# Third attention layer: transposing the probabilities by DMA in place of TensorE

### What does this kernel compute?

```python
def odd_mixer(y, w_in, w_out, rel_table):
    B, S, _ = y.shape
    proj = y @ w_in
    q, k, v = jnp.split(proj, (C_DIM, 2 * C_DIM), axis=-1)
    ...
    rel = jnp.arange(CHUNK)[:, None] + pad - jnp.arange(band)[None, :]
    idx = jnp.clip(rel, -REL_CLIP, REL_CLIP) + REL_CLIP
    bias = rel_table[:, idx]
    o = chunk_band_attention(q, k, v, C_PREV_CHUNKS, bias, None)
    return o.reshape(B, S, C_DIM) @ w_out

def chunk_band_attention(...):
        ...
        s = jnp.einsum('bqhgd,bjhd->bhgqj', q_c, k_c).astype(F32) * scale
        s = s + bias.reshape(Hkv, G, CHUNK, band).astype(F32)
        s = jnp.where(valid, s, -jnp.inf)
        p = jax.nn.softmax(s, axis=-1)
        o = jnp.einsum('bhgqj,bjhd->bqhgd', p.astype(v.dtype), v_c)
```

### What does the change do?

In slot i VectorE now also splits the scaled probabilities of slot i-1, 32-bit numbers seen as pairs of 16-bit words, into a plane of low words and a plane of high words. ScalarE issues one transposing DMA for each of the two heads on these planes, and in the slot two later joins the transposed planes again to 32-bit numbers. The TensorE transposes go, and the value products come one slot later. The slots after step 192 are spaced anew, and a 29th is added. The buffers of the planes lie in places that are otherwise unused in this stage.

```diff
-SLOTS = {84 + 16 * i // 3 if i < 21 else 196 + 28 * (i - 21) // 6: i for i in range(28)}
+SLOTS = {84 + 16 * i // 3 if i < 21 else 196 + 4 * (i - 21): i for i in range(29)}
...
         def slot_pe(pe, i):
 
-            u = i - 2
-            if 0 <= u < STEPS:
-                w = blocks_of(u)[3]
-                pe.wait_ge(w_normed, u + 1)
-                if u >= 1:
-                    pe.wait_ge(w_copied, u)
-                for hh in range(2):
-                    for j in range(w // P):
-                        ins = pe.transpose(bank(TURN_BANK + hh)[:, j * P:(j + 1) * P], weigh_at(u, hh)[:, j * P:(j + 1) * P], ident)
-                ins.then_inc(w_turned, 1)
...
-            u = i - 3
+            u = i - 4
             if 0 <= u < STEPS:
                 c, s, own, _ = blocks_of(u)
                 pe.wait_ge(w_copied, u + 1)
...
         def slot_act(eng, i):
 
-            u = i - 2
+            u = i - 3
             if 0 <= u < STEPS:
                 w = blocks_of(u)[3]
-                eng.wait_ge(w_turned, u + 1)
+                eng.wait_ge(w_crossed[u % 2], 32 * (u // 2 + 1))
                 if u >= 2:
                     eng.wait_ge(w_weighed, u - 1)
-                both = bank(TURN_BANK, 2).rearrange("p (a t) -> p a t", a=2)
-                eng.activation(turned_at(u)[:, :, 0:w], both[:, :, 0:w], ACT.Copy).then_inc(w_copied, 1)
-            c, s = divmod(i - 6, NPARTS)
+                for hh in range(2):
+                    to = turned_words[:, (u % 2 * 2 + hh) * 2 * T:(u % 2 * 2 + hh) * 2 * T + 2 * w]
+                    ins = eng.activation(to.rearrange("p (w s) -> p w s", s=2),
+                                         crossed[u % 2][hh][:, 0:2 * w].rearrange("p (s w) -> p w s", s=2), ACT.Copy)
+                ins.then_inc(w_copied, 1)
+            u = i - 1
+            if 0 <= u < STEPS:
+                w = blocks_of(u)[3]
+                eng.wait_ge(w_halved, u + 1)
+                if u >= 2:
+                    eng.wait_ge(w_copied, u - 1)
+                for hh in range(2):
+                    eng.dma_start_transpose(crossed[u % 2][hh][:, 0:2 * w].rearrange("p (b q) -> p b q", q=P),
+                                            halves_at_slot(u, hh)[:, 0:2 * w]).then_inc(w_crossed[u % 2], 16)
+            c, s = divmod(i - 7, NPARTS)
...
         def slot_dve(eng, i, link):
...
                 ins.then_inc(w_normed, 1)
+                eng.wait_ge(w_normed, u + 1)
+                if u >= 2:
+                    eng.wait_ge(w_crossed[u % 2], 32 * (u // 2))
+                words = weigh_words[:, u % 2 * 4 * T:(u % 2 + 1) * 4 * T].rearrange("p (a w s) -> p a s w", a=2, s=2)[:, :, :, 0:w]
+                to = halves[:, u % 2 * 4 * T:(u % 2 + 1) * 4 * T].rearrange("p (a n) -> p a n", a=2)[:, :, 0:2 * w]
+                eng.tensor_copy(to.rearrange("p a (s w) -> p a s w", s=2), words).then_inc(w_halved, 1)
...
-            c, s = divmod(i - 6, NPARTS)
+            c, s = divmod(i - 7, NPARTS)
```

More of the change, by code:

```diff
@@ L8 @@
 U32 = mybir.dt.uint32
+U16 = mybir.dt.uint16
 ALU = mybir.AluOpType
@@ L197, in build @@
         w_lo = new("w_lo", 2 * PAIR, F32R)
+        halves_at = place[0]
         gate = new("gate", T)
@@ L202, in build @@
         shifted = new("shifted", T + 2)
+        sq_at = place[0]
         sq = new("sq", 2 * T)
@@ L209, in build @@
         tiny = new("tiny", 256)
+        spare_at = place[0]
+        new("spare", T)
         arena_words = (place[0] - base + 3) // 4
@@ L251, in build @@
         mask3 = up_at("mask3", P, 26)
+        weigh_words, turned_words = weigh[:, :].bitcast(U16), turned[:, :].bitcast(U16)
+        halves = at("halves", [P, 8 * T], U16, halves_at)
+        crossed = [[at(f"crossed{k}{hh}", [P, 2 * T], U16, o) for hh, o in enumerate(pair)]
+                   for k, pair in enumerate(((sq_at, sq_at + ROOM), (act_at + 27 * ROOM, spare_at)))]
         ps = ctx.enter_context(nc.psum_tensor("ps", [P, 8 * T], F32))
@@ L321, in build @@
         w_normed = sem("w_normed")
-        w_turned = sem("w_turned")
+        w_halved = sem("w_halved")
+        w_crossed = [sem(f"w_crossed{k}") for k in range(2)]
         w_copied = sem("w_copied")
@@ L459, in weigh_at, with halves_at_slot @@
             return chunk(weigh, u % 2 * 2 + hh)
+        def halves_at_slot(u, hh):
+            return halves[:, (u % 2 * 2 + hh) * 2 * T:(u % 2 * 2 + hh + 1) * 2 * T]
         def turned_at(u):
@@ L538, in slot_dve @@
             if 0 <= u < STEPS:
-                c, s, own, _ = blocks_of(u)
+                c, s, own, w = blocks_of(u)
                 rows = 2 * len(own)
@@ L542, in slot_dve @@
                 link(eng.reciprocal(INV[:, part_col(u, n=rows)], ROW[:, part_col(u, n=rows)]))
-                for part, (n, at_, w) in enumerate(own):
+                for part, (n, at_, n_keys) in enumerate(own):
                     for hh in range(2):
-                        p = weigh_at(u, hh)[:, at_:at_ + w]
+                        p = weigh_at(u, hh)[:, at_:at_ + n_keys]
                         ins = eng.tensor_scalar(p, p, INV[:, part_col(u, part, hh)], None, ALU.mult)
                 ins.then_inc(w_normed, 1)
+                eng.wait_ge(w_normed, u + 1)
[4 more added lines that the diff above has]
+                eng.tensor_copy(to.rearrange("p a (s w) -> p a s w", s=2), words).then_inc(w_halved, 1)
             if 0 <= i < STEPS:
```

### What does the profiler show before the change?

One profiled execution on the slowest core, in us unless ns is written; L12 is line 12 of the kernel. 1 busy time (PEld: TensorE's weight loads), 2 busy tenths in 40 slices (PEclk: granted clock), 3 DMA queues, 4 the chain that ended last, 5 costly groups with the idle time before them and its releaser, 6 DMA issues.

```text
span 2090.5 us, 27487 instructions
## 1 busy us (share of the span) xinstructions
PE 2080.6 (100%) x10546; PEld 1712.4 (82%) x10546; DVE 1156.8 (55%) x1903; ACT 738.2 (35%) x1139; POOL 122.3 (6%) x137
## 2 busy tenths in 40 slices
PE   9999999999999999999999999999999999999999
PEld 8888888778888888988788888888877798888887
DVE  5444433786444433587777666533655667666433
ACT  5222222354322222453454232222545553223222
POOL 0000000400000000000001000000422120000001
PEclk9999999999999999999999999999999999999999
DMA  8322233312222223321222322223322122222232
GB/s 264 123 85 98 76 97 108 126 47 96 98 86 98 95 83 95 104 101 61 66 81 72 109 83 97 86 91 104 122 81 86 56 82 101 100 100 85 79 98 81
DMA packets 35292, 198.92 MB, mean 95 GB/s; under 512 B 3984, under 2 KB 7360, under 8 KB 18832
## 3 DMA queue, kind: packets, MB, share of 16 engines
q1 hardware_dynamic: 31616, 184.50, 26.2%
q0 software_dynamic: 2992, 12.45, 2.0%
q10 hardware_dynamic: 608, 0.93, 0.2%
HBM read 195.22 MB, written 7.38 MB: 97 GB/s over the span
## 4 chain that ended last, share of the span: by engine, by line
PE 98%; DVE 1%; POOL 1%; ACT 0%; issue 0%; DVEq 0%
PE ps L1111 30%; PE ps L1113 29%; PE ps L1112 29%; PE ps L495 1%; PE ps L508 1%; PE ps L630 1%; PE ps L647 1%; PE ps L480 1%; PE ps L615 1%; PE ps L718 0%; PE ps L1088 0%; ACT x_split L1642 0%; PE ps L1098 0%; PE ps L1133 0%; DVE x_split L2010 0%; POOL h L2442 0%
## 5 line engine op out<-in xcount | busy, mean ns | idle before, releaser
L1111 PE MATMUL ps<-x_split,w_hi 128*128 128x512 f32 (+1 forms) x1774 | 700.0, 395 | 0.0
L1113 PE MATMUL ps<-x_split,w_lo 128*128 128x512 f32 (+1 forms) x1774 | 687.8, 388 | 0.0
L1112 PE MATMUL ps<-x_split,w_hi 128*128 128x512 f32 (+1 forms) x1774 | 687.4, 387 | 0.0
L1546 ACT ACTIVATE w_hi<-raw 128x2048 fp32r<-128x2048 f32 (+3 forms) x144 | 242.2, 1682 | 494.6 <-PE ps L1113 494.6
L1111 PEld LDWEIGHTS ps<-x_split,w_hi 128*128 128x128 f32 x1774 | 333.1, 188 | 78.4 <-issue 11.8
L1113 PEld LDWEIGHTS ps<-x_split,w_lo 128*128 128x128 f32 x1774 | 333.1, 188 | 68.9
L1112 PEld LDWEIGHTS ps<-x_split,w_hi 128*128 128x128 f32 x1774 | 333.3, 188 | 67.8 <-issue 2.8
L1574 DVE TENSOR_TENSOR w_lo<-raw,w_hi 128x2048 fp32r<-128x2048 f32 (+3 forms) x144 | 287.8, 1999 | 178.5 <-ACT w_hi L1546 178.0
L1111 PE MATMUL ps<-act,w_hi 128*128 128x512 f32 (+1 forms) x1026 | 375.9, 366 | 0.4 <-DVE prod L727 0.3
L1113 PE MATMUL ps<-act,w_lo 128*128 128x512 f32 (+1 forms) x1026 | 371.8, 362 | 0.0
L1112 PE MATMUL ps<-act,w_hi 128*128 128x512 f32 (+1 forms) x1026 | 371.8, 362 | 0.0
(11 more groups left out here) (250 smaller groups left out, 1768.0 us busy)
## 6 DMA issues: line engine op xcount, KB each, us to landing
raw<-in_w_up SPq DMA_DIRECT2D x87, 1024.0 KB, 4.9
raw<-in_w_in SPq DMA_DIRECT2D x28, 1024.0 KB, 4.8
raw<-in_w_down SPq DMA_DIRECT2D x29, 768.0 KB, 4.2
raw<-in_w_down SPq DMA_DIRECT2D x29, 640.0 KB, 3.9
raw<-in_w_out SPq DMA_DIRECT2D x12, 1024.0 KB, 4.9
skew<-scratch POOLq DMA_DIRECT2D x1, 5120.0 KB, 32.1
biases<-skew POOLq DMA_DIRECT2D x16, 256.0 KB, 3.0
raw<-in_w_down SPq DMA_DIRECT2D x3, 896.0 KB, 4.5
```

Source lines behind the costliest of these rows:

```text
L1111: pe.matmul(own, hi, rhs_hi, start=start, stop=False)
L1112: pe.matmul(own, hi, rhs_lo, start=False, stop=False)
L1113: return pe.matmul(own, lo, rhs_hi, start=False, stop=stop)
L1546: eng.activation(w_hi[:, w], raw[:, w], ACT.Copy).then_inc(hi_rounded, 1)
```

### How fast was the old version?

| what | value |
|---|---|
| time, median of 3 runs | 2091.92 us (2091.79 to 2092.04) |
| span of the profiled execution | 2090.5 us |
| TensorE busy | 2080.6 us (100%) |
| VectorE busy | 1156.8 us (55%) |
| ScalarE busy | 738.2 us (35%) |
| GpSimd busy | 122.3 us (6%) |
| transfers, mean over the span | 95 GB/s |
| TensorE on the chain that ended last | 98% |
| VectorE busy in 1600 to 1620 us (attention) | 11.63 of 20 us |
| ScalarE busy in 1600 to 1620 us | 10.76 of 20 us |

### Faster or slower?

Change in run time: +2.2%.

The changed kernel takes 2137.28 us (median of 4 runs, 2137.01 to 2138.02) against 2091.98 us of the kernel before on the same chip: ratio 1.0217, 95% interval 1.0202 to 1.0231. It is 45.3 us slower. The whole loss arises where the change acts: the last load of this layer's output weights is issued at 1717.4 us in place of 1671.7 us, 45.7 us later (first line of before, second of after: count, ns min/median/max of one issue, first and last start). Up to 1526 us and in the last 400 us of the span TensorE is busy as long as before (1522 us, and 394.4 of the 400 us).

A forecast was written before the change was run, and what follows sets the result against it. The prediction took TensorE to bound the kernel: 2091.9 us less 20.0 us of transposes gives 2071.9 us, and some 5 us of stalls makes 2077 us. The range was 2071 to 2118 us.

The forecast's parts named there:

- The added work: Third layer's attention: VectorE's split takes 1.0 to 1.3 us a slot, ScalarE's joins about 0.8 us more.
- The bytes: Transposed words travel two slots early: nearest transfer landed after 5.6 us, against some 10 us in two slots.
- The ring: Attention slots: ScalarE issues ahead of exponentials that VectorE needs before scaling and splitting; about 3.9 us plus both issues.
- a slower outcome by way of the issues: Two issues hold ScalarE 3.5 us, the ring grows to 7.4 us, kernel about 2125 us; slower had chance 0.38.
- about 1 us for the two issues of a slot: ScalarE's queue in the attention: assumed cost of issuing the transposing transfers, about 1 us, with no row showing it.
- 1.2 us a slot left for the issues: Attention slots of about 5.1 us against a ring of about 3.9 us: 1.2 us remain for both issues.
- the bound: Whole kernel: 2091.9 us less the transposes' 20.0 us gives 2071.9 us.
- the term of 20.0 us: TensorE in the third layer's attention: 160 transposes go, 0.125 us each, 20.0 us in all, all on the path.

### Why was the prediction wrong?

**The main cause.** The transposing DMAs are issued from ScalarE's queue, and each issue stops that queue for about 1.3 us (median 1.32). In the changed kernel the attention's slots run at the pace of a ring, a chain of steps in which each waits for the one ahead of it and the last lets the first of the next slot begin: ScalarE issues two transfers and takes exponentials, VectorE scales and splits, ScalarE issues again. Two issues a slot are 2.7 us in that ring, and all 48 are about 62 us of the 210 us that the attention takes. With the same transposes issued by SyncE, and SyncE's loop of weight loads written out for it, the kernel takes 2079.8 us in place of 2137.3: the place of the issue is worth 57.5 us. The rest of the change gains 12.3 us against the kernel before, and 57.5 less 12.3 is, to 0.1 us, the 45.3 us that were lost.

**What was right.** The added work was sized well: the split was put at 1.0 to 1.3 us and took 0.99 to 1.23. The bytes were held to land early enough, and in the changed kernel ScalarE never stood idle for them. The ring itself was named as the danger, and a slower outcome by way of the issues, 2125 us, was named with it. That this number lay within 12 us of the measured 2137.3 us is in part luck, since it took the issues for longer than they are (3.5 us a slot) and the rest of the ring for shorter. The range given ended at 2118 us and left this outcome out, though slower had a chance of 0.38.

**What failed first: the size of the issue.** The prediction took about 1 us for the two issues of a slot, with no row behind it. They took 2.6 to 3.1 us in every slot. The trace before has no transposing issue, but it does have issues from ScalarE's own queue, those of the very transfer that the prediction used for the landing (count, ns min/median/max of one):

```profile
L1786 ACTq DMA_DIRECT2D g_swap<-proj x4: 474/566/615, 406.3 to 1000.0; - x4
```

Two such plain issues are already 1.13 us, so 1 us lay below the nearest row. Plain copies of the changed kernel's tiles, issued from ScalarE, measured 0.55 us; a transposing issue costs 2.4 times that.

**What failed second: the ring was drawn too small.** It was put at 3.9 us plus the issues for a slot of 512 keys. The chain of waits of such a slot has 8.01 us, of which 2.9 are issues and 3.9 what the prediction counted; the other 1.2 us are a piece of the next weight, rounded by ScalarE (0.53) after the exponentials and subtracted by VectorE (0.69) ahead of its scaling. Both engines run in program order, so work for another product, put between two steps of a ring, belongs to the ring. An estimate by the prediction's own way of adding, which takes all slots as this one: the issues at their true size make the slot 3.9 + 2.9 = 6.8 us, 0.8 us more than the 5.97 us that it took before, or 20 us in 24 slots; the weight piece adds 1.2 us a slot, 29 us more. The two make 49 us where 45 were measured, and neither alone comes near.

Where the prediction saw 1.2 us a slot left for the issues, 0.3 us in three slots was left. Without any issue three slots need 16.4 us by the ring, and TensorE's own work in them is 19.17 - 20 x 0.125 = 16.7 us by estimate, from the 19.17 us of the kernel before and its 20 transposes at the prediction's price. This is why plain copies from ScalarE, with issues of 0.55 us, took 2100.5 us, 8 us more than the kernel before.

**What the gain would have been.** The transposes on TensorE were put at 20.0 us, all of it on the path, so that 2071.9 us was the bound. With SyncE issuing, the kernel stays 7.9 us above it. Two windows, each from 1526 us to 400 us before the end of the span, tell most of it (length, then busy time of TensorE, its weight loads, VectorE, ScalarE and GpSimd, TensorE's granted clock, share of the DMA engines, GB/s; the kernel before, then SyncE issuing):

```profile
1526.00:1690.50 164.50, 164.50 (x1048) 123.84 (x1047) 97.16 (x285) 82.88 (x198) 32.78 (x36) 1.00 0.23 75
1526.00:1677.30 151.30, 147.39 (x885) 104.68 (x886) 121.70 (x309) 105.44 (x222) 31.91 (x36) 1.00 0.73 153
```

TensorE's busy time falls by 17.1 us and not by 20.0, and 3.9 us of idle time come in, while the chain runs mostly through VectorE and ScalarE, with the split in it. By this the term of 20.0 us was 2.9 us too large. Where they wait for nothing, the scores now start 0.32 us after the last matmul of the product (1591.70 and 1592.02 us); the transposes had started 0.23 us after it (1617.70 and 1617.93 us), so taking out six transposes gains 0.66 us and not 0.75; over 24 slots that is 2.2 of the 2.9 us. The last 1 us of the 7.9 is not settled.

The Trainium skill, "DMA: Bandwidth & Descriptors", section "Rules for kernel authors", says that spreading DMAs over the issuing engines brings no bandwidth and only saves sequencer issue time. This case agrees, with its numbers: the bytes land in 3.3 us when ScalarE issues and in 3.5 us when SyncE does, and the issue time taken off ScalarE is worth 57.5 us.

### What carries over to other kernels?

A DMA issue is work of the engine that issues it, though the busy time doesn't show it: price it from a row of the same kind of transfer, and where there is none, take the range of outcomes from that gap. Put issues on the engine that has no part in the ring (here SyncE), and have few large ones. When a ring of waits is added up, walk through every engine's program from one step to the next and count all that stands between, also what serves another product; a chain of waits that holds none of the bounding engine tells that such a ring has taken over.

### What did the hardware show that was not expected?

Three kinds of issue held a sequencer for three times: 0.33 us for a load of 1,024 KB of weights from HBM (from SyncE), 0.55 us for a plain copy between two SBUF tiles of 192 or 256 KB (from ScalarE), 1.32 us for a transposing one of the same tiles (1.29 us from SyncE, and 1.29 us for half a tile).

Transposing also costs the DMA engines more. The page's queue lines (packets, MB, share of 16 engines over the span), first of the changed kernel with its transposes and then with plain copies in their place, both from ScalarE's queue, which also carries 0.93 MB of other transfers:

```profile
q10 hardware_dynamic: 43104, 11.43, 3.1%
```

```profile
q10 hardware_dynamic: 7520, 11.42, 1.5%
```

For the same bytes there are six times the packets and twice the engines' time, and the landing grew from 2.5 to 3.3 us. The Trainium skill, "Advanced Engine Details and Errata", section "X-Bar Transpose (TRN2)", states that transposing DMAs are as fast as regular ones; at these sizes the rows here do not bear that out. With SyncE issuing, the DMA engines were busy 82% at 165 GB/s from 1600 to 1620 us, and the kernel was still faster.

An issue can run while the engine finishes earlier instructions: with the issues moved behind the exponentials, some 0.8 us of the first one lay beside them.

TensorE's granted clock fell in the changed kernel after some of TensorE's waits. It stood idle for 3.4 us up to 1607.33 us, waiting for VectorE; from 1608.5 to 1611.5 us the granted clock read 0.50, the lower of its two levels (1.2 GHz), while TensorE was busy throughout; after that it was back at 1.00 (2.4 GHz). Between 1530 and 1715 us no TensorE stands on the chain of waits, so there the low clock costs nothing. Behind that TensorE does: after a wait of 4.3 us the matmuls from 1717.76 to 1720.75 us follow each other in 0.43 us in place of 0.23, seven times, which costs about 1.4 us of the 45. With SyncE issuing, the clock read 1.00 in all windows of the attention.
